# Softmax weights left unscaled in two prompt attention stages; each head's reciprocals go through memory and scale the outputs on GpSimd

**Trace summary.** One profiled execution on the slowest core, in us unless ns is written; L12 is line 12 of the kernel. 1 busy time (PEld: TensorE's weight loads), 2 busy tenths in 40 slices (PEclk: granted clock), 3 DMA queues, 4 the chain that ended last, 5 costly groups with the idle time before them and its releaser, 6 DMA issues. The chain is left out here.

```text
span 2619.5 us, 41638 instructions
## 1 busy us (share of the span) xinstructions
PE 2389.8 (91%) x14715; PEld 2122.8 (81%) x14715; DVE 1541.6 (59%) x2582; ACT 996.2 (38%) x2013; POOL 990.9 (38%) x743
## 2 busy tenths in 40 slices
PE   5999999999989998988889777797899999999985
PEld 4999999988867788867666555585899999998864
DVE  7766666655596223365543555565866666664565
ACT  7222222233353112466533365534422222233443
POOL 1544444434460000065621366422544444434452
PEclk9999999999999999998899787898999999999998
DMA  4444444367573220100054200133344444446664
GB/s 149 137 147 134 150 131 149 117 226 240 175 245 125 96 99 7 44 3 1 1 218 158 82 1 1 49 105 105 99 133 147 133 151 139 155 164 227 199 200 145
DMA packets 244229, 326.67 MB, mean 125 GB/s; under 512 B 31857, under 2 KB 138481, under 8 KB 242065
## 3 DMA queue, kind: packets, MB, share of 16 engines
q1 hardware_dynamic: 244112, 325.20, 37.9%
HBM read 230.31 MB, written 94.69 MB: 124 GB/s over the span
## 5 line engine op out<-in xcount | busy, mean ns | idle before, releaser
L62 PE MATMUL ffn_bank<-x_hi,ffn_w_w_hi 128*128 128x256 f32 (+1 forms) x2464 | 735.2, 298 | 25.8 <-DVE x_lo L969 25.2
L63 PE MATMUL ffn_bank<-x_lo,ffn_w_w_hi 128*128 128x256 f32 (+1 forms) x2464 | 732.9, 297 | 0.0
L64 PE MATMUL ffn_bank<-x_hi,ffn_w_w_lo 128*128 128x256 f32 (+1 forms) x2464 | 732.7, 297 | 0.0
L62 PEld LDWEIGHTS ffn_bank<-x_hi,ffn_w_w_hi 128*128 128x128 f32 x2464 | 471.2, 191 | 28.5 <-DVE x_lo L969 27.6
L63 PEld LDWEIGHTS ffn_bank<-x_lo,ffn_w_w_hi 128*128 128x128 f32 x2464 | 471.6, 191 | 0.0
L64 PEld LDWEIGHTS ffn_bank<-x_hi,ffn_w_w_lo 128*128 128x128 f32 x2464 | 471.2, 191 | 0.0
L738 POOL TENSOR_TENSOR ffn_split_dn_lo<-ffn_in_dn_raw,ffn_split_dn_hi 128x512 fp32r<-128x512 f32 x176 | 250.2, 1426 | 286.7 <-ACT ffn_split_dn_hi L805 281.4
L724 POOL TENSOR_TENSOR ffn_w_w_lo<-gu_raw,ffn_w_w_hi 128x512 fp32r<-128x512 f32 x176 | 240.3, 1367 | 299.1 <-ACT ffn_w_w_hi L755 299.0
L1001 DVE TENSOR_TENSOR ffn_split_a_lo<-ffn_in_a_raw,ffn_split_a_hi 128x512 fp32r<-128x512 f32 (+2 forms) x176 | 218.5, 1257 | 172.7 <-ACT ffn_split_a_hi L807 172.6
L724 POOL TENSOR_TENSOR ffn_w_w_lo<-ffn_w_s,ffn_w_w_hi 128x512 fp32r<-128x512 f32 x132 | 193.0, 1464 | 298.3 <-ACT ffn_w_w_hi L755 298.3
L62 PE MATMUL ffn_bank<-ffn_split_dn_hi,ffn_split_a_hi 128*128 128x512 f32 x704 | 279.2, 397 | 18.2 <-DVE ffn_split_a_lo L1001 16.1
(11 more groups left out here) (424 smaller groups left out, 4305.2 us busy)
## 6 DMA issues: line engine op xcount, KB each, us to landing
gu_raw<-in_w_ffn_gu SPq DMA_DIRECT2D x88, 512.0 KB, 5.2
ffn_w_w_raw<-in_w_ffn_down SPq DMA_DIRECT2D x22, 1024.0 KB, 5.0
a_rows<-ffn_w_a_st SPq DMA_DIRECT2D x44, 512.0 KB, 2.9
t_rows<-ffn_w_w_raw SPq DMA_DIRECT2D x88, 256.0 KB, 2.4
s_rows<-ffn_w_a_st SPq DMA_DIRECT2D x88, 256.0 KB, 2.3
ffn_in_dn_raw<-in_w_ffn_down SPq DMA_DIRECT2D x88, 256.0 KB, 3.8
ffn_in_dn_raw<-t_rows SPq DMA_DIRECT2D x88, 256.0 KB, 3.5
ffn_in_a_raw<-s_rows SPq DMA_DIRECT2D x88, 256.0 KB, 3.2
```

Source lines behind the costliest of these rows:

```text
L62: pe.matmul(out, w_hi, x_hi, start=first, stop=False)
L63: pe.matmul(out, w_hi, x_lo, start=False, stop=False)
L64: return pe.matmul(out, w_lo, x_hi, start=False, stop=last)
```

**Timings so far.**

| | us |
|---|---|
| Median of 3 runs | 2626.76 (2623.7 to 2628.73) |
| The profiled execution | 2621.32 |
| Its span | 2619.5 |
| PE busy | 2389.8 (91%) |
| DVE, ACT, POOL busy | 1541.6, 996.2, 990.9 |
| Mean granted clock of TensorE | 0.954 of full |

**Task.**

```python
s = q @ k.T * scale                       # MLA: 96 wide; FoX: 64 wide, plus lq[t] - lk[s]
s = where(visible, s, -inf)               # MLA: by chunks of 64; FoX: causal per frame
p = softmax(s, axis=-1)
o = p @ v                                 # 64 wide
```

**Modification.** Tile weights are no longer scaled. `flip_row` waits for the exponent alone. When a head's eight rows are through, DVE takes one reciprocal of its 8 x 128 sums (t = 6); SP writes it to memory (4 KB) and reads it back as a broadcast to 64 partitions, where query rows lie along the free axis. DVE instead of ACT copies the outputs out of PSUM to `o_raw`, and POOL multiplies `o_raw` with the broadcast rows into `acc`. POOL's `double` and `v_low` move in its program; the loads of `w_out` all go to ACT's queue, in the last head's first step. The core of the diff (MLA; FoX has the same lines but for those shown):

```diff
 # DMA, both stages
+                def spread(n):
+                    sp.wait_ge(inverted, n + 1)
+                    sp.dma_start(inverse_out[n, :].rearrange("(p t) -> p t", t=PT), inverse[:, n % 2, :]).then_inc(inverse_at, 16)
+                    sp.wait_ge(inverse_at, 16 * (n + 1))
+                    if n:
+                        sp.wait_ge(o_taken, 2 * n)
+                    sp.dma_start(scale_rows[:, :], inverse_out[n, :].partition_broadcast(VD)).then_inc(scale_in, 16)
                 load_next(sp)
+                for n in range(H):
+                    spread(n)
+                sp.wait_ge(scale_in, 16 * H)
 # PE
                 def flip_row(g):
-                    pe.wait_ge(normed, g + 1)
+                    pe.wait_ge(exped, g + 1)
...
-                                    pe.wait_ge(o_taken, 2 * n)
+                                    pe.wait_ge(o_copied, 2 * n)
 # ACT
-                        if n and t == EARLY_OUT_STEP:
-                            take(n - 1, 0)
-                        if n and t == LATE_OUT_STEP:
-                            take(n - 1, 1)
-                for h in range(HALVES):
-                    take(H - 1, h)
 # DVE
-                def invert(g):
-                    dve.wait_ge(exped, g + 1)
-                    dve.reciprocal(inverse[:, g:g + 1], total[:, g:g + 1]).then_inc(inverted, 1)
+                def invert(n):
+                    dve.wait_ge(exped, PT * n + PT)
+                    if n >= 2:
+                        dve.wait_ge(inverse_at, 16 * (n - 1))
+                    dve.reciprocal(inverse[:, n % 2, :], total[:, PT * n:PT * n + PT]).then_inc(inverted, 1)
+
+                def copy_out(n, h):
+                    dve.wait_ge(pv_ok, 2 * n + h + 1)
+                    if n:
+                        dve.wait_ge(o_taken, 2 * n + h - 1)
+                    dve.tensor_copy(o_raw[:, h, :], out_of[h]).then_inc(o_copied, 1)
...
                         if n + 1 < H and t in PREP_STEP:
                             low(n + 1, PREP_STEP[t])
-                    if g + LEAD < ROWS:
-                        invert(g + LEAD)
+                        if n and t == EARLY_OUT_STEP:
+                            copy_out(n - 1, 0)
+                        if n and t == LATE_OUT_STEP:
+                            copy_out(n - 1, 1)
+                        if t == INVERT_STEP:
+                            invert(n)
+                for h in range(HALVES):
+                    copy_out(H - 1, h)
 # POOL
-                def normalise(g):
-                    n, t = divmod(g, PT)
-                    row = p[:, g % NP_ROWS, 0:(t + 1) * P]
-                    pool.wait_ge(inverted, g + 1)
-                    pool.tensor_scalar(row, row, inverse[:, g:g + 1], None, ALU.mult).then_inc(normed, 1)
+                def normalise(n, h):
+                    pool.wait_ge(o_copied, 2 * n + h + 1)
+                    pool.wait_ge(scale_in, 16 * (n + 1))
+                    pool.tensor_tensor(acc[n % 2 * VD:n % 2 * VD + VD, h * HT:h * HT + HT, n // 2 * P:n // 2 * P + P], o_raw[:, h, :].rearrange("d (t p) -> d t p", p=P),
+                                       scale_rows[:, :].rearrange("d (p t) -> d t p", t=PT)[:, h * HT:h * HT + HT, :], ALU.mult).then_inc(o_taken, 1)
+                    pool.wait_ge(o_taken, 2 * n + h + 1)
...
+                for n in range(H):
+                    if n:
+                        normalise(n - 1, 0)
+                    v_low(n)
+                    pool.wait_ge(v_lo_ok, n + 1)
+                    if n:
+                        normalise(n - 1, 1)
+                for h in range(HALVES):
+                    normalise(H - 1, h)
```

FoX alone: POOL's loop has the next head's doubles first, SP's loop alternates decay rows and `spread`, and ACT issues all eight pieces of `w_out`:

```diff
 # SP
-                load_first(sp)
-                for n in range(2, H):
-                    decay_rows(n)
-                sp.wait_ge(turned, PREP * H)
-                load_rest(sp)
+                for n in range(H):
+                    if n + 2 < H:
+                        decay_rows(n + 2)
+                    spread(n)
+                sp.wait_ge(scale_in, 16 * H)
 # ACT, in the steps, after exponent(g + LEAD)
+                        if n == H - 1 and t == 0:
+                            act.wait_ge(turned, PREP * H)
+                            load_next(act)
 # POOL
+                for n in range(H):
+                    for r in range(PREP if n + 1 < H else 0):
+                        double(n + 1, r)
+                    if n:
+                        normalise(n - 1, 0)
+                    v_low(n)
...
```

More of the change, by code:

```diff
@@ L1722, in _ @@
                 pool.wait_ge(key_copied, 1)
-                for g in range(-LEAD, ROWS):
-                    n, t = divmod(g, PT)
-                    if g + LEAD < ROWS:
-                        normalise(g + LEAD)
-                    if g == 0:
-                        pool.wait_ge(key_lo, 2)
-                        pool.wait_ge(normed, LEAD + 1)
-                        pool.tensor_copy(kT_lo[1][NOPE:QW, :], plain(kT_lo[0][NOPE:QW, :])).then_inc(key_copied, 1)
-                        pool.wait_ge(key_copied, 2)
-                    if g >= 0 and t == V_STEP:
-                        v_low(n)
+                pool.wait_ge(key_lo, 2)
+                pool.tensor_copy(kT_lo[1][NOPE:QW, :], plain(kT_lo[0][NOPE:QW, :])).then_inc(key_copied, 1)
+                pool.wait_ge(key_copied, 2)
+                for n in range(H):
[7 more added lines that the diff above has]
+                    normalise(H - 1, h)
 def load_fox_rows(sp, fox_rows, rows, loaded, which):
@@ L1738, in load_fox_rows, with fox_prompt @@
         sp.dma_start(rows[n][:, :, :], fox_rows[n, 0:SEQ, :].rearrange("(t p) n -> p t n", p=P)).then_inc(loaded[n == 2], 16)
-def fox_prompt(nc, ident, ident_bf, mask_bf, decay, rows, loaded, acc, v_parts, decayT, load_first, load_rest):
+def fox_prompt(nc, ident, ident_bf, mask_bf, decay, rows, loaded, acc, v_parts, decayT, inverse_out, load_next):
     scale = 64 ** -0.5
@@ L1928, in v_high @@
                     act.activation(v_hi[n % 2][:, :, :], v_rows(n), ACT.Copy).then_inc(v_hi_ok, 1)
-                def take(n, h):
-                    act.wait_ge(pv_ok, 2 * n + h + 1)
-                    act.activation(acc[n % 2 * VD:n % 2 * VD + VD, h * HT:h * HT + HT, HALF + n // 2 * P:HALF + n // 2 * P + P], out_of[h].rearrange("p (t n) -> p t n", n=P), ACT.Copy).then_inc(o_taken, 1)
                 for hf in range(HALVES):
@@ L2014, in _ @@
                     double(0, r)
-                for g in range(-LEAD, ROWS):
-                    n, t = divmod(g, PT)
-                    if g >= 0 and n + 1 < H and t in PREP_STEP:
-                        pool.wait_ge(normed, g + LEAD)
-                        double(n + 1, PREP_STEP[t])
-                    if g + LEAD < ROWS:
-                        normalise(g + LEAD)
-                    if g >= 0 and t == V_STEP + 2:
-                        v_low(n)
+                for n in range(H):
+                    for r in range(PREP if n + 1 < H else 0):
+                        double(n + 1, r)
+                    if n:
+                        normalise(n - 1, 0)
+                    v_low(n)
+                    pool.wait_ge(v_lo_ok, n + 1)
+                    if n:
+                        normalise(n - 1, 1)
+                for h in range(HALVES):
+                    normalise(H - 1, h)
 NEW = DECT
@@ L2688, in layer @@
     a_rows = [nc.dram_tensor(f"a_rows{n}", [FF, T], F32, kind="Internal").ap() for n in range(2)]
+    inverse_rows = [nc.dram_tensor(f"inverse_rows{n}", [H, SEQ], F32, kind="Internal").ap() for n in range(2)]
     s_rows, t_rows = [[nc.dram_tensor(f"{what}_rows{n}", [4, FPAIRS * P, HALF], F32, kind="Internal").ap() for n in range(2)] for what in "st"]
```

77 lines of the change are left out of this document (43 added, 34 removed).

**Predicted.** PE was taken as the limit, stopped by POOL's scaled weights and, in FoX, V's late low part. Gains of 3.6 us in MLA and 27.7 in FoX, together 31.3, take 2626.8 to 2595.5 us; range 2575 to 2613.

**Outcome.** New time over old: 0.9836, so faster.

The kernel after takes 2583.16 us (median of 4 runs, 2580.64 to 2584.73), the kernel before on the same chip 2625.73. The ratio is 0.9836, 95% interval 0.9819 to 0.9853: 43 us less. Predicted were 2595.5 us and a gain of 31.3. The profiled executions are 2621.32 and 2584.53 us, their spans 2619.5 and 2582.4, 37.1 us apart. All of that comes from the two stages, which are 40.9 us shorter together; the other stages, whose instructions are the same, are 3.8 us longer in the profile after.

The account below looks back on a forecast made before the run.

Parts of the forecast that it names:

- The ceiling and what is late next: PE's waits for POOL, 72.1 us, are the ceiling; ahead of tile 6, DVE's low part of tile 5 is late next.
- The copy at 0.61 us on the path, tile 6 earlier by 0.3 in MLA and 0.34 in FoX: DVE's late output copy, between step 4's low part and tile 7's maximum, adds 0.61 us; tile 6's transposes still start earlier.
- The 64 small reciprocals: nothing: A stage's 64 small reciprocals become 8; they sat in DVE's slack in the ring, so nothing is gained.
- In MLA PE has no further wait after tile 6: 5.46 us: From tile 6's transposes to the next head's tile-2 scores MLA takes 5.46 us, one half-clock stretch included; low clock kept.
- FoX after tile 6 like MLA, 5.35 us: With V's low part early, FoX's 8.94 us from tile 6's transposes to the next head's tile-2 scores become 5.35.
- The allowance of 0.4 for a second low stretch: In FoX, 0.4 us a head off the gain for a likelier second half-clock stretch, which costs 1.1 us.
- The multiply at 1.3 us: POOL's 64x512 multiply ahead of FoX's V low part takes 1.3 us, so that part is ready before PE wants it.
- rival 2: V's low part stays late behind POOL's multiply in FoX (3.23 us each): 11 us back, 2606; 0.14 together with another rival.
- `w_out` on ACT: 0.3: ACT issues eight `w_out` pieces in 3.7 us in the last head's step 0; 0.3 us not hidden, 3.7 at worst.
- The last heads, 2.1 us in MLA and 4.1 in FoX: Gain in each stage's last head: shorter wait ahead of tile 6, and in FoX no 3.55 us wait for V's low part.
- The first (the clock holds): Rival: PE's clock holds or the ring is looser than thought; up to 30 us more gain, 2565; chance 0.10.
- The fourth: Rival: POOL's program order makes PE wait; slower from a multiply of about 6.7 us, 2650 at 10 us; chance 0.05.

Follow-up runs that it names:

- e4: Kernel after with DVE making tile 5's low part ahead of tile 7's maximum; ratio to the kernel before 0.9816.
- e8: Kernel after with PE's gap ahead of tile 6 filled with superfluous products and the outputs' copies on ACT again; ratio to the kernel before 0.9749.
- e3: Kernel after with POOL's multiply done twice, the first result overwritten with the same; ratio to the kernel before 0.9908.
- e5: Kernel after with PE's gap ahead of tile 6's transposes filled with superfluous score products; ratio to the kernel before 0.9796.
- e2: Kernel after with the outputs' copies on ACT again, in the steps where they were before; ratio to the kernel before 0.9830.

**Why the prediction was right, and where it was small.**

The direction, the new wait and its place were right; the gain was 31.3 predicted, 43 measured (37 between the two profiles). The stages, from their first PE instruction to that of the next stage: MLA 211.5 us before, 205.1 after (6.5 less, 3.6 predicted); FoX 232.5 and 198.0 (34.5 less, 27.7 predicted). So by stages 9.6 us were missed. Below, heads 0 to 6 are the seven distances between tile 7's maxima; the last head is what follows its own maximum.

- **The ceiling and what is late next** (DVE's low part of tile 5 in place of POOL): right. The first low group is what PE waits for in both stages, confirmed by e4.
- **The copy at 0.61 us on the path, tile 6 earlier by 0.3 in MLA and 0.34 in FoX**: right. Tile 6's transposes come 0.83 (MLA) and 0.87 us (FoX) sooner after tile 7's maximum, and the maximum 0.53 to 0.6 later; e8 measures the copy at 0.6.
- **"The 64 small reciprocals: nothing"**: this step failed in part. The reciprocal of tile 7 made DVE wait for the exponent ahead of tile 8's maximum; that interval went from 2.55 to 2.06 us (table above). Whether it was itself on the path is open.
- **"In MLA PE has no further wait after tile 6: 5.46 us"**: this was mis-sized. It is 5.14 us after (1177.95 to 1183.09). The low stretch is as long as before, but it begins earlier: the last 0.75 us of PE's wait already has a granted 0.53, where in the head of the earlier trace rows the wait ends at 0.99 (windows, after, then before).

```profile
1177.20:1177.95 0.75, 0.00 (x0) 0.03 (x1) 0.75 (x3) 0.71 (x1) 0.52 (x1) 0.53 0.00 0
```

```profile
1229.60:1230.20 0.60, 0.00 (x0) 0.00 (x0) 0.29 (x2) 0.28 (x2) 0.60 (x2) 0.99 0.00 0
```

While PE waits, a low clock costs nothing; half of some 0.7 us, an estimate from these rows, is the 0.32. The rest of MLA's surplus is mostly the clock too: one distance in seven with a second low stretch, not two, and head 0, where PE's wait is 2.0 us and not 2.6, without any (22.65 us, before 24.65; 0.9 less was predicted). Heads 0 to 6 are 6.0 us shorter together, 2.7 predicted: 3.3 of the 9.6 us missed. The distances alike in their low stretches lost 0.4 to 0.5 us each, close to the 0.3 of the prediction.
- **FoX after tile 6 like MLA, 5.35 us**: right, 5.30 in the head shown. **The allowance of 0.4 for a second low stretch**: it did not come. I had read one stretch a head; the kernel before had about 10 us at half clock in FoX, and the kernel after has 3.4. With the first steady head at 4.05 us less (27.33 to 23.28) and one head of 21.81 without any low stretch, heads 0 to 6 are 30.3 us shorter together, 25.1 predicted: 5.2 of the 9.6 us missed.
- **The multiply at 1.3 us**: 1.51 us in the middle of FoX's 16 (1.51 to 1.66). By the Trainium skill (GPSIMD Engine Reference, Performance pitfalls for Q7 kernels) it was an estimated 1.9; the direction was the skill's, the size is nearer to the row. V's low part was in time by 0.2 us, not 0.9: the multiply is 0.2 us longer, PE takes V up 0.71 us after the transposes' start and not 0.95, and the rest lies in the handovers. A price on it was too low as well: rival 2 had a multiply of 3.23 us at 11 us of the gain; e3, with two of 1.51 in a row, loses 19, the second low stretch being what the sum left out.
- **Transfers hidden: 0**: right. The broadcast of 256 KB landed in 3.6 us and POOL waited for it only where nothing hung on it.
- **`w_out` on ACT: 0.3**: right in kind. ACT issued for 3.84 us (3.7 predicted), and the distance from head 6 to head 7 shrank by 4.3 us all the same, as the others did.

```profile
1630.47 0.87 ACTq L2603 DMA_DIRECT2D w_out_raw<-in_w_out  x2
...
1631.37 2.97 ACTq L2603 DMA_DIRECT2D w_out_raw<-in_w_out  x6
...
1634.38 0.38 ACT L1953 ACTIVATE fox_early_hi<-fox_flip 128x256 fp32r<-128x256 f32 x1 [3.25 <-issue]
```

- **The last heads, 2.1 us in MLA and 4.1 in FoX**: from tile 7's maximum to PE's last instruction of the stage it is 15.3 us before and 12.9 after in MLA (2.5 less), 17.3 and 11.5 in FoX (5.9 less). MLA's wait ahead of tile 6 went from 2.86 to 1.67 us, about 1.5 predicted.
- **Stage ends 1.5 us each**: PE's idle time grew by 1.8 (MLA, 2.82 to 4.60) and 2.1 us (FoX).

Of the rivals, the second (V's low part late behind the multiply) did not happen, but e3 shows that it was one more multiply away. The first (the clock holds) happened in part: what the clock had left to give is the 11 us of e5. The fourth had the right place; at 1.51 us the multiply was far from its 6.7.

**What to carry to other kernels.**

An engine that does two jobs in program order delays the second by the first: look for a small result that someone needs soon (here V's low part, 1.3 us) behind long work, and move it first; that cost no more than six lines and gave 21 us. Before you price a stretch at half clock (1.1 to 1.6 us a head here), ask whether PE or another engine sets the distance there: the same filling gave 11 us in the kernel after, where PE was the limit, and in FoX nothing in the kernel before, where POOL was. An edit whose time shows nothing can still be worth keeping: read the distance from head to head by stage, since a gain in one and a lost clock in the other cancel (e2), and come apart once the clock is held (e8). The reverse holds too: a gain in time can be the clock alone (e4), so compare heads that are alike in their low stretches.

**What the hardware showed that I had not expected.**

- Superfluous matmuls made the kernel faster: e5 against the kernel after, 0.9796 against 0.9838.
- Low stretches were about 3.4, 6.7 or 10 us long in a head. Which head has one is not settled by the gap alone: 1.15 and 1.17 us of idle time in FoX, one head at full clock, the next not, and 0.63 us in an MLA head with one and in its neighbours without (e5).
- The same low stretch can cost less when it begins while PE still waits: 5.14 us against 5.46 from tile 6's transposes to the next head's tile-2 scores in MLA.
- POOL's 64x512 multiply with a step of 32 bytes in one input took 1.51 us, the 128x512 subtraction beside it 1.27. DVE took 1.06 us for the same multiply out of PSUM, against 0.67 us for the copy.
